# Keys that stay in PSUM until their norm is known, and an earlier product of the queries, in a hybrid encoder layer on 8 cores

## The chip, the cores and the metric

One Trainium2 chip, all 8 cores, each running the same program on its own data. The metric is device time in microseconds of the slowest core. The kernel before takes 502.78 us, the median of 3 runs (502.51 to 503.73).

The engines: TensorE (PE, its weight loads PEld) multiplies matrices out of SBUF into PSUM, which has 8 banks of 512 fp32 columns. VectorE (DVE), ScalarE (ACT) and GpSimd (POOL) do the rest. SyncE (SP) issues all transfers. Each engine has its own queue, worked off in order; semaphores tie them together.

## The reference

One encoder layer on two groups of tokens, 1024 ("prompt") and 256 ("sample"). What matters here is the head of the layer:

```
xn = rmsnorm(x);  proj = xn @ w_in          # 3*512 Hyena, 256 q latent, 128 kv latent, 32 rotary key
y_hyena = x0 * (long_conv(x1 * v) + bias)   # filters by a small sine network
q  = rmsnorm(q_lat) @ w_q_b                 # 8 heads x 96
kv = rmsnorm(kv_lat) @ w_kv_b               # 8 heads x (64 key + 64 value)
k  = concat(k_nope, k_rope)                 # 32 rotary columns, shared by the heads
q, k = rope(rmsnorm(q)), rope(rmsnorm(k))   # norm over the 96 columns of a head
x += concat(rmsnorm(y_hyena), rmsnorm(softmax(q k') v)) @ w_out
x += relu(rmsnorm(x) @ w_mlp1)^2 @ w_mlp2;  x += sigmoid(x @ w_gate) * rmsnorm(p @ w_ple)
```

## The kernel before

Each core makes the keys, values and the long convolution's spectra for all 1280 tokens (10 tiles of 128, `TT`), and everything else for its own 128 prompt and 32 sample tokens (`OP`, `OS`, together `TO` = 160). The stages, in the order of TensorE's queue:

1. The Hyena projections of all tokens (`shared_first`, `shared`, line 564), in split precision: high and low parts of x and of the weights, three products each. In between, the small network of the filters (line 528).
2. The kv latents of all tokens (`latent`), the gate of the own tokens (`own_gate`, line 713), the transposes of the normed latents (line 628), the query latent of the own tokens (`query_latent`, line 723).
3. The lag loop, blocks n = 0 to 12: the subject of the change.
4. Scores, softmax and values per head; the mixing layer; the two MLP layers in split precision (lines 918, 919); the gate and the result.

In block n of the lag loop TensorE's queue holds: the spectrum of the previous filter block (`filter_spectrum`, lines 675, 676, banks 1 and 2), the next filter block (`filter_block`, lines 641, 643, bank 0), keys and values of tile n together (`keys_values`, line 661, six products into banks 5 and 6, the 64 key and 64 value columns of a head side by side), the transposes of the scaled keys of tile n-2 in two halves of four heads (`turn_keys`, line 690, bank 7), and between the halves the spectrum of a segment of z (`z_spectrum`, lines 701, 702, banks 3 and 4). Blocks 2 and 5 also have the product of the queries (`queries`, line 759), first the prompt's then the sample's tokens, into banks 5 and 6. Keys and values end with block 9, block 10 has no segment, blocks 11 and 12 have the last two segments, and block 12 turns the queries.

The other queues of a block:

- ScalarE: multiplies the spectrum's sign in while evicting (`spectrum_out`), evicts turned keys (`keys_out`), evicts values and a raw copy of the keys (`values_out`, lines 1147, 1151), squares the raw keys, and one block later scales the 64 columns of each head by that head's factor `rk` (`key_nope`, line 1165, eight instructions). Then the decay of the next filter block.
- VectorE: sums the squares of the previous tile (`key_sums`), the filter block times its decay (`filter_block`), the segment's filter spectrum (`segment`), query steps in blocks 3 to 8, the complex products (`products`), and last the shared rotary key times `rk` for the previous tile (`key_norm`, line 1673).
- GpSimd: the power -1/2 that gives `rk` (line 1402), and three additions of the products to the accumulators `Y` (line 1405).

The own queries' latent is evicted with the token's factor `rxot`, squared and summed, normed on GpSimd and VectorE, turned on TensorE (line 746) and evicted as `qlT`; the queries' product follows in block 2. The order is written out by hand on each engine. TensorE's part of the loop's body ends so:

```
if n < TT:
    keys_values(n)
if 2 <= n <= TT + 1:
    turn_keys(n - 2, 0)
...
if n in QUERIES_AT:
    queries(QUERIES_AT.index(n))
```

Of the kernel before, what the change touches and what calls it, by code (L numbers as in the profile page):

```python
# [28 lines left out]
P = 128  # L29
# [42 lines left out]
QUERIES_AT = [2, 5]  # L72

# [23 lines left out]
def build(nc, A, OUT):  # L97
    with ExitStack() as ctx:
# [73 lines left out]
        kvb = [at(f"kvb{s}", KVR, 208256 + 640 * s) for s in range(2)]  # L172


        KT = at("KT", NH * T, 8192, parts=QK)
        kraw = [at(f"kraw{s}", HW, 49152 + 2048 * s) for s in range(2)]
# [27 lines left out]
        qlat = at("qlat", 2 * QL, 79872)  # L204
# [3 lines left out]
        qlsq = at("qlsq", QL, 57344)  # L208
# [83 lines left out]
        def hidden_halves(m, half):  # L292
# [35 lines left out]
        kvp_mm, v_ev, k_ev, k_sq, kms_ready, rk_ready, kf_done, ktr_mm, kt_ev, v_ones = [  # L328
            sem(n) for n in ("kvp_mm", "v_ev", "k_ev", "k_sq", "kms_ready", "rk_ready", "kf_done",
# [5 lines left out]
        ql_mm, ql_ev, ql_sq, ql_ms, ql_pow, ql_norm, qlt_mm, qlt_ev, qp_mm, q_ev, q_sq, q_red, q_step, qf_done, qtr_mm, qt_ev = [  # L335
            sem(n) for n in ("ql_mm", "ql_ev", "ql_sq", "ql_ms", "ql_pow", "ql_norm", "qlt_mm", "qlt_ev", "qp_mm", "q_ev",
# [178 lines left out]
        def _(pe):  # L515
# [130 lines left out]
            def keys_values(t):  # L646

                if t == 0:
# [4 lines left out]
                    pe.wait_ge(ql_ev, 1)  # L653
                else:
                    pe.wait_ge(v_ev, t)
                    pe.wait_ge(k_ev, t)
                    pe.wait_ge(q_ev, sum(t > n for n in QUERIES_AT))
                high, low = cols(kvnT, t, P), cols(kvlo, t, KVR)[:, 0:KVL]
                for x, w in ((high, wkvh), (high, wkvl), (low, wkvh)):
                    for n in range(2):  # L660
                        ins = mm(bank(5 + n), x, cols(w, n, BANK), start=x is high and w is wkvh, stop=x is low,
                                 skip_group_check=True)
                ins.then_inc(kvp_mm, 1)

            def filter_spectrum(n):

                pe.wait_ge(kb_mul, n + 1)
                if n == 0:
                    pe.wait_ge(rows_in, 112)
# [8 lines left out]
            def turn_keys(t, g):  # L678
# [3 lines left out]
                else:  # L682
# [4 lines left out]
                    else:  # L687
                        pe.wait_ge(ql_ev, 2)
# [4 lines left out]
            def z_spectrum(s):  # L693
# [3 lines left out]
                else:  # L697
                    pe.wait_ge(x0_ev, 8)
                    pe.wait_ge(qlt_ev, 2)
# [16 lines left out]
            def query_latent():  # L716
# [4 lines left out]
                for s, (a, n) in enumerate(((0, OP), (OP, OS))):  # L721
                    for k in range(KD):
                        ins = mm(bank(6 + s, QL)[0:n, :], cols(xow, k, XO)[:, a:a + n], cols(wql, k, QL),
                                 start=k == 0, stop=k == KD - 1)
                    ins.then_inc(ql_mm, 1)
# [15 lines left out]
            def turn_query_latent():  # L741

                pe.wait_ge(ql_norm, 2)
                for s, (a, n) in enumerate(((0, OP), (OP, OS))):
                    for k in range(2):
                        ins = nc.tensor.transpose(bank(3)[:, k * TO + a:k * TO + a + n],
                                                  qlat[0:n, s * QL + k * P:s * QL + k * P + P], ident[0:n, 0:n])
                ins.then_inc(qlt_mm, 1)

            def queries(s):  # L750

                a, n = ((0, OP), (OP, OS))[s]
                pe.wait_ge(wqb_in, 16)

                pe.wait_ge(k_ev, QUERIES_AT[s] + 1)
                pe.wait_ge(v_ev, QUERIES_AT[s] + 1)
                for c, w in ((0, BANK), (BANK, NH * QK - BANK)):
                    for k in range(2):
                        ins = mm(ps[0:n, 5 * BANK + c:5 * BANK + c + w], qlT[:, k * TO + a:k * TO + a + n],
# [3 lines left out]
            def turn_queries():  # L763
# [4 lines left out]
                pe.wait_ge(k_ev, TT)  # L768
# [202 lines left out]

            shared_first({0: lambda: (filter_layer(0, 0), filter_layer(0, 1)), 1: lambda: filter_layer(0, 2)})
# [14 lines left out]
            for n in range(NB + 1):  # L987
# [10 lines left out]
                if n == 1:  # L998
# [1078 lines left out]
```

## Time and profile before

| | |
|---|---|
| median of the runs | 502.78 us |
| profiled execution, own time | 502.97 us |
| its span (slowest core, 7) | 501.2 us (497.8 to 501.2 over the cores) |
| TensorE busy | 476.6 us, 95% |
| VectorE, ScalarE, GpSimd busy | 336.5 (67%), 265.5 (53%), 111.2 us (22%) |
| DMA | 67.53 MB, 135 GB/s on average |

The span runs from the first to the last instruction of a core. Busy shares are averages over stages with different limits, so a stage is read by itself. L564 is line 564 of the kernel. A row of the timeline has the start, the time from the first start to the last end, engine, line, operation, output and inputs with sizes, and the number of instructions; square brackets hold the idle time before it and what ended that. An fp32 product is shown as two instructions. Matmul ends are modelled, so starts are the safer reading.

### The profile page before, as it was taken

Reading aid. Unit: us, or ns where it says so; the run is one execution under the profiler, and the core shown is the slowest. Engines: PE = TensorE matmul, PEld = TensorE weight load, DVE = VectorE, ACT = ScalarE, POOL = GpSimd, SP = SyncE. Lnnn points to the kernel's source line nnn. Section 1 sums busy time; section 2 is a strip of 40 time slices with the busy share of each in tenths; the row PEclk is TensorE's granted clock in tenths of the full one; section 3 lists DMA queues with packets and bytes.
Section 4 is the critical chain, followed back from the end, with each engine's and each line's share of the span. In section 5 each row is a group of like instructions: output and inputs, shape, how many; then the busy total and the mean of one; then the engine's idle time right before and its main releaser. Section 6 shows DMA issues by size and latency. Waiting matters only on the chain. (4 is left out here: it accounts for less than half of the span.)

```text
span 501.2 us, 7350 instructions; the slowest of 8 cores (497.8 to 501.2 us)
## 1 busy us (share of the span) xinstructions
PE 476.6 (95%) x2906; PEld 404.3 (81%) x2906; DVE 336.5 (67%) x407; ACT 265.5 (53%) x452; POOL 111.2 (22%) x79
## 2 busy tenths in 40 slices
PE   0999999999999999999979999999999999999996
PEld 0688687888899955545445899999999999999995
DVE  2470588836344338899985566665999987676765
ACT  3595643422224489888765022253666666555553
POOL 0000130000000144879794410031322222000000
PEclk9998999999999999999998999988999999999998
DMA  8989711202042200000002910309786897878701
GB/s 211 320 289 270 207 43 43 95 1 84 1 119 92 90 1 0 1 1 1 1 0 72 314 49 2 127 1 287 261 271 214 268 298 260 254 255 264 242 29 52
DMA packets 19270, 67.53 MB, mean 135 GB/s; under 512 B 2594, under 2 KB 3587, under 8 KB 18980
## 3 DMA queue, kind: packets, MB, share of 16 engines
q1 hardware_dynamic: 19236, 67.06, 42.7%
q8 instruction: 23, 0.38, 0.3%
q14 instruction: 11, 0.09, 0.1%
HBM read 66.40 MB, written 0.66 MB: 134 GB/s over the span
## 5 line engine op out<-in xcount | busy, mean ns | idle before, releaser
L1480 DVE TENSOR_TENSOR wsl<-ring,wsh 128x1024 fp32r<-128x1024 f32 x69 | 90.8, 1337 | 22.8 <-ACT wsh L1244 22.5
L1244 ACT ACTIVATE wsh<-ring 128x1024 fp32r<-128x1024 f32 x69 | 72.8, 1058 | 37.3 <-PE ps L919 37.3
L918 PE MATMUL ps<-xwp,wsh 128*128 128x320 f32 x256 | 66.4, 347 | 0.0
L918 PE MATMUL ps<-hidp,wsh 128*128 128x320 f32 x256 | 66.1, 346 | 0.0
L564 PE MATMUL ps<-XH,wh 128*128 128x512 f32 (+1 forms) x192 | 51.6, 378 | 12.3 <-ACT wh L1076 11.5
L919 PE MATMUL ps<-xwp,wsl 128*128 128x160 f32 x256 | 60.4, 236 | 0.0
L919 PE MATMUL ps<-hidp,wsl 128*128 128x160 f32 x256 | 60.4, 236 | 0.0
L1405 POOL TENSOR_TENSOR Y<-Y,prod 128x512 f32<-128x512 f32 (+1 forms) x30 | 48.8, 1639 | 18.4 <-DVE prod L1480 16.9
L564 PEld LDWEIGHTS ps<-XH,wh 128*128 128x128 f32 x192 | 33.1, 196 | 21.2 <-issue 15.1
L564 PE MATMUL ps<-XL,wh 128*128 128x512 f32 (+1 forms) x192 | 49.4, 367 | 0.0
L564 PE MATMUL ps<-XH,wl 128*128 128x512 f32 (+1 forms) x192 | 48.9, 364 | 0.0
L919 PEld LDWEIGHTS ps<-xwp,wsl 128*128 128x128 f32 x256 | 48.9, 191 | 0.0
L919 PEld LDWEIGHTS ps<-hidp,wsl 128*128 128x128 f32 x256 | 48.9, 191 | 0.0
L918 PEld LDWEIGHTS ps<-xwp,wsh 128*128 128x128 f32 x256 | 48.0, 188 | 0.0
L918 PEld LDWEIGHTS ps<-hidp,wsh 128*128 128x128 f32 x256 | 48.0, 188 | 0.0
L564 PEld LDWEIGHTS ps<-XL,wh 128*128 128x128 f32 x192 | 33.1, 196 | 5.9
L564 PEld LDWEIGHTS ps<-XH,wl 128*128 128x128 f32 x192 | 32.8, 194 | 5.8
L1405 POOL TENSOR_TENSOR hidp<-hq,hidp 128x480 fp32r<-128x480 f32 (+1 forms) x11 | 18.1, 1641 | 47.2 <-ACT hidp L1358 47.2
L1480 DVE TENSOR_TENSOR prod<-ps,turned 128x1024 f32<-128x1024 f32 x20 | 23.5, 1216 | 2.9 <-PE ps L702 2.6
L1480 DVE TENSOR_TENSOR uraw<-ps,RX 128x1024 f32<-128x1024 f32 (+1 forms) x12 | 9.3, 820 | 22.9 <-PE ps L564 22.4
L1402 POOL TENSOR_TENSOR kvr<-kvms,half 128x10 f32<-128x10 f32 x1 | 2.0, 1970 | 102.3 <-DVE kvms L1486 102.3
L1232 ACT ACTIVATE PT<-ps 128x1024 f32<-128x1024 f32 x8 | 8.2, 1024 | 28.8 <-PE ps L844 28.8
(243 smaller groups left out, 954.1 us busy)
## 6 DMA issues: line engine op xcount, KB each, us to landing
ring<-ring SPq DMA_DIRECT2D x81, 512.0 KB, 5.4
xraw<-xT SPq DMA_DIRECT2D x8, 640.0 KB, 12.1
xtok<-xtok SPq DMA_DIRECT2D x10, 512.0 KB, 6.8
ring<-wz SPq DMA_DIRECT2D x8, 512.0 KB, 9.3
early<-ring SPq DMA_DIRECT2D x3, 512.0 KB, 5.8
wql<-wql SPq DMA_DIRECT2D x1, 1024.0 KB, 5.8
plew<-plew SPq DMA_DIRECT2D x1, 1024.0 KB, 13.6
fmask<-mask SPq DMA_DIRECT2D x2, 384.0 KB, 11.7
```

The source lines that it names most:

```text
L564: ins = mm(acc(i)[:, a:a + n], cols(w[i % 3], k, P), x[:, k * T + a:k * T + a + n], start=k == 0 and w is wh and x is XH, stop=k == KD - 1 ...
L918: mm(out, cols(wsh[i % SPLIT], k, P), moving, start=k0 + k == 0, stop=k0 + k == last)
L919: ins = mm(out[:, 0:TO], cols(wsl[i % SPLIT], k, P), moving[:, 0:TO], start=False, stop=k0 + k == last, skip_group_check=True)
L1232: fn(PT[h % 2][:, :], ps[:, b * BANK:(b + 2) * BANK], ACT.Exp).then_inc(s_exp, 1)
L1244: fn(wsh[i % SPLIT][:, :], raw_tile(r)[:, :], ACT.Copy).then_inc(ws_hi, 1)
L1402: G.tensor_tensor(out, x, exponent, ALU.pow).then_inc(done, 1)
L1405: return G.tensor_tensor(out, a, b, op)
L1480: return V_.tensor_tensor(out, a, b, op)
```

## The change

- The key and value columns of the kv weights are stored apart. `keys` (three products into bank 5 or 6) and `value_rows` (three into the other) take the place of `keys_values`; the banks swap from tile to tile, and the values go last in the block.
- The raw copy of the keys goes. ScalarE squares the keys out of PSUM, VectorE sums them in the same block, GpSimd raises them to -1/2, and VectorE's new `key_straight` writes the 512 key columns scaled from PSUM to `kf`. ScalarE's `key_rotated` scales the 32 rotary columns instead of the 64 others, a block later.
- The query latent is computed turned (weights stationary, 160 tokens streaming), evicted without its token's factor, and squared; four sums on TensorE with a column of ones give the mean square. The factors are multiplied into the queries' norm. The four transposes go.
- Both `queries` products move into block 0, ahead of the first spectrum, into banks 3 and 4 and banks 1 and 2; ScalarE copies them out there. Their squares, sums, norm and rotation stay where they were.
- GpSimd clears a tile `warm`, and TensorE begins with 14 products on it (`warm_up`).

```diff
+QUERY_BANK = [3, 1]
 # tensor
+            def warm_up():
+                pe.wait_ge(const_ready, 2)
+                for n in range(14):
+                    mm(bank(7, 2 * KVR), warm[:, 0:P], warm[:, :], start=True, stop=True)
-            def keys_values(t):
+            def latents_by(t, b, half, done):
+                high, low = cols(kvnT, t, P), cols(kvlo, t, KVR)[:, 0:KVL]
+                for x, w in ((high, wkvh), (high, wkvl), (low, wkvh)):
+                    ins = mm(bank(b), x, cols(w, half, BANK), start=x is high and w is wkvh, stop=x is low)
+                ins.then_inc(done, 1)
+            def keys(t):
...
+                    pe.wait_ge(v_ev, t)
+                latents_by(t, 5 + t % 2, 0, kk_mm)
+            def value_rows(t):
...
+                    pe.wait_ge(kn_done, t)
+                latents_by(t, 6 - t % 2, 1, kvp_mm)
 query_latent
-                for s, (a, n) in enumerate(((0, OP), (OP, OS))):
+                for m in range(2):
                     for k in range(KD):
...
+                        ins = mm(cols(bank(6), m, TO), wql[:, k * QL + m * P:k * QL + m * P + P], cols(xow, k, XO)[:, 0:TO],
+                                 start=m == 0 and k == 0, stop=k == KD - 1, skip_group_check=True)
+            def query_latent_sums():
+                pe.wait_ge(ql_sq, 1)
...
+                        ins = mm(bank(7)[0:n, s:s + 1], qlsq[:, k * TO + a:k * TO + a + n], ones[:, 0:1],
+                                 start=s == 0 and k == 0, stop=k == 1, skip_group_check=True)
 loop
                 if n < TT:
-                    keys_values(n)
+                    keys(n)
+                if n == 0:
+                    queries(0)
+                    queries(1)
+                    query_latent_sums()
...
+                if n < TT:
+                    value_rows(n)
 # scalar
+            def key_square(t):
+                act.wait_ge(kk_mm, t + 1)
...
+                fn(ksq[:, :], bank(5 + t % 2), ACT.Square).then_inc(k_sq, 1)
+            def key_rotated(t):
...
+                    ins = fn(kf[t % 2][:, h * QK + NOPE:(h + 1) * QK], kvt[:, t * KVR + KVL:(t + 1) * KVR], ACT.Identity,
+                             scale=rk[:, t * NH + h:t * NH + h + 1])
 loop
+                if 1 <= n <= TT:
+                    values_out(n - 1)
                 if n:
                     spectrum_out(n - 1)
+                if n < TT:
+                    key_square(n)
+                if n == 0:
+                    query_out(0)
+                    query_out(1)
 # vector
-            def key_norm(t):
+            def key_straight(t):
...
+                r = cols(rk, t, NH).unsqueeze(2).broadcast_to([P, NH, NOPE])
+                tt(heads(kf[t % 2], QK)[:, :, 0:NOPE], heads(bank(5 + t % 2), NOPE), r, ALU.mult).then_inc(kn_done, 1)
 loop
-                if 1 <= n <= TT:
-                    key_sums(n - 1)
                 if n < NB:
                     filter_block(n)
                 if seg_at(n) is not None:
                     segment(seg_at(n))
+                if n < TT:
+                    key_sums(n)
...
                     products(seg_at(n))
-                if 1 <= n <= TT:
-                    key_norm(n - 1)
...
+                if n < TT:
+                    key_straight(n)
```

## Rows read from the trace of the kernel before

**Rows 1.** TensorE's waits, whole span: who waited for whom, us in total, times, longest.
```profile
PE ps L564 <- ACT wh L1076: 11.5, 1, 11.5
PE ps L690 <- DVE kf L1480: 2.9, 4, 1.0
PE ps L690 <- ACT KT L1186: 1.3, 1, 1.3
```

**Rows 2.** Windows: length, busy us of PE, PEld, DVE, ACT, POOL; granted clock, DMA share, GB/s.
```profile
33.00:47.00 14.00, 14.00 (x66) 12.14 (x65) 2.92 (x3) 8.44 (x14) 0.00 (x0) 0.81 0.91 267
206.75:213.84 7.09, 7.09 (x28) 3.78 (x27) 7.05 (x8) 6.53 (x17) 6.59 (x5) 1.00 0.01 2
181.84:274.61 92.77, 88.26 (x301) 44.81 (x301) 76.73 (x98) 74.17 (x177) 67.14 (x45) 0.98 0.03 8
262.60:266.00 3.40, 3.40 (x6) 1.29 (x4) 0.42 (x1) 2.30 (x9) 1.07 (x1) 0.51 0.00 0
```

**Rows 3.** Timeline of TensorE in the lag loop.
```profile
197.02 2.82 PE L759 MATMUL ps<-wqb,qlT 128*128 128x512 f32 x8
199.67 1.02 PE L675 MATMUL ps<-kb,dft 128*128 128x512 f32 x2
...
202.67 0.72 PE L661 MATMUL ps<-wkvh,kvnT 128*128 128x512 f32 x2
...
204.16 0.60 PE L690 MATMUL ps<-ident,kf 128*96 128x128 f32 x4
...
206.31 0.60 PE L690 MATMUL ps<-ident,kf 128*96 128x128 f32 x4
206.75 1.02 PE L675 MATMUL ps<-kb,dft 128*128 128x512 f32 x2
...
213.84 1.02 PE L675 MATMUL ps<-kb,dft 128*128 128x512 f32 x2
...
224.72 1.12 PE L675 MATMUL ps<-kb,dft 128*128 128x512 f32 x2
...
238.96 1.09 PE L675 MATMUL ps<-kb,dft 128*128 128x512 f32 x2
...
269.61 1.02 PE L675 MATMUL ps<-kb,dft 128*128 128x512 f32 x2
...
274.61 3.66 PE L809 MATMUL ps<-qT,KT 96*128 96x32 f32 x32
```

**Rows 4.** Timeline of VectorE, just before and in the loop.
```profile
178.83 0.68 DVE L1480 TENSOR_TENSOR brow<-fbias,brow 1x512 fp32r<-1x512 f32 x1 [0.54 <-ACT brow L1138]
...
190.68 0.43 DVE L1480 TENSOR_TENSOR kf<-kvt,rk 128x256 f32<-128x256 f32 x1 [1.17 <-POOL rk L1402]
...
208.78 1.75 DVE L1480 TENSOR_TENSOR kf<-kvt,rk 128x256 f32<-128x256 f32 x1
...
211.63 0.68 DVE L1480 TENSOR_TENSOR kb<-ps,dec 128x512 f32<-128x512 f32 x1
```

**Rows 5.** Timeline of GpSimd around the same block.
```profile
207.88 5.04 POOL L1405 TENSOR_TENSOR Y<-Y,prod 128x1024 f32<-128x1024 f32 x3 [0.36 <-DVE prod L1480]
212.89 1.64 POOL L1402 TENSOR_TENSOR rk<-kss,half 128x8 f32<-128x8 f32 x1
```

**Rows 6.** Timeline of TensorE from the gate to the first filter block.
```profile
164.11 9.11 PE L713 MATMUL ps<-xow,ring 128*128 128x164 f32 x64
...
174.72 7.19 PE L723 MATMUL ps<-wql,xow 128*128 128x256 f32 x32
181.84 1.12 PE L641 MATMUL ps<-w,hst 128*128 128x512 f32 x2
```

**Rows 7.** Timeline of TensorE at the start.
```profile
11.52 1.40 PE L564 MATMUL ps<-XH,wh 128*128 128x512 f32 x3 [11.52 <-ACT wh L1076]
...
17.62 1.93 PE L528 MATMUL ps<-feat,fw 33*64 33x512 f32 x4
19.47 0.85 PE L564 MATMUL ps<-XH,wh 128*128 128x512 f32 x3
```

**Rows 8.** Timeline of VectorE at the start.
```profile
15.50 1.55 DVE L1483 SCALAR_TENSOR_TENSOR XL<-xraw,prm,XH 128x1280 fp32r<-128x1280 f32 x1 [1.17 <-ACT XH L1064]
```

More of the change, by code:

```diff
@@ L172, in build @@
         kvb = [at(f"kvb{s}", KVR, 208256 + 640 * s) for s in range(2)]
+        warm = at("warm", 2 * KVR, 208256)
         KT = at("KT", NH * T, 8192, parts=QK)
-        kraw = [at(f"kraw{s}", HW, 49152 + 2048 * s) for s in range(2)]
         turned = [at(f"turned{s}", 2 * HW, 57344 + 4096 * s) for s in range(2)]
@@ L652, in keys_values @@
                     pe.wait_ge(x0_ev, 8)
-                    pe.wait_ge(ql_ev, 1)
                 else:
                     pe.wait_ge(v_ev, t)
[L656 to L663, printed above, removed]
+                latents_by(t, 5 + t % 2, 0, kk_mm)
+            def value_rows(t):
+                if t == 0:
+                    pe.wait_ge(ql_sq, 1)
+                    pe.wait_ge(qlt_ev, 2)
+                else:
+                    pe.wait_ge(kn_done, t)
+                latents_by(t, 6 - t % 2, 1, kvp_mm)
             def filter_spectrum(n):
@@ L668, in filter_spectrum @@
                 if n == 0:
+                    pe.wait_ge(q_ev, 2)
                     pe.wait_ge(rows_in, 112)
@@ L767, in turn_queries @@
                 pe.wait_ge(v_ev, TT)
-                pe.wait_ge(k_ev, TT)
+                pe.wait_ge(kn_done, TT)
                 for h in range(NH):
@@ L1003, in _ @@
                     turn_keys(n - 2, 1)
-                if n in QUERIES_AT:
-                    queries(QUERIES_AT.index(n))
+                if n < TT:
+                    value_rows(n)
             sample_scores()
@@ L1164, in key_nope @@
                 for h in range(NH):
-                    ins = fn(kf[t % 2][:, h * QK:h * QK + NOPE], cols(kraw[t % 2], h, NOPE), ACT.Identity,
+                    ins = fn(kf[t % 2][:, h * QK + NOPE:(h + 1) * QK], kvt[:, t * KVR + KVL:(t + 1) * KVR], ACT.Identity,
                              scale=rk[:, t * NH + h:t * NH + h + 1])
-                ins.then_inc(kn_done, 1)
+                ins.then_inc(kf_done, 1)
             def spectrum_out(n):
@@ L1423, in _ @@
             G.memset(half[:, :], -0.5).then_inc(const_ready, 1)
+            G.memset(warm[:, :], 0.0).then_inc(const_ready, 1)
             pool.wait_ge(const_ready, 1)
@@ L1435, in _ @@
             pool.wait_ge(ring_used, R_X0 + CT)
-            pool.wait_ge(ql_mm, 2)
+            pool.wait_ge(ql_mm, 1)
             for v in (VP, VS):
@@ L1440, in _ @@
                 G.memset(Y[part][:, :], 0.0).then_inc(v_ones, 1)
-            for s, n in enumerate((OP, OS)):
-                pool.wait_ge(ql_ms, s + 1)
-                power(qr[0:n, s:s + 1], qms[0:n, s:s + 1], half[0:n, 0:1], ql_pow)
             for n in range(NB + 1):
-                if 1 <= n <= TT:
-                    pool.wait_ge(kms_ready, n)
-                    power(cols(rk, n - 1, NH), cols(kss, n - 1, NH), half[:, 0:NH], rk_ready)
+                if n < TT:
+                    pool.wait_ge(kms_ready, n + 1)
+                    power(cols(rk, n, NH), cols(kss, n, NH), half[:, 0:NH], rk_ready)
+                if n == 0:
+                    for s, rows in enumerate((OP, OS)):
+                        pool.wait_ge(ql_ms, s + 1)
+                        power(qr[0:rows, s:s + 1], qms[0:rows, s:s + 1], half[0:rows, 0:1], ql_pow)
                 if n - 1 in QUERIES_AT:
@@ L1697, in query_latent, with query_scale @@
                 n = (OP, OS)[s]
-                dve.wait_ge(ql_sq, s + 1)
+                dve.wait_ge(qlt_mm, 1)
+                r = rxot[0:n, s:s + 1]
+                ts(qss[0:n, s:s + 1], bank(7)[0:n, s:s + 1], r, r, ALU.mult, ALU.mult).then_inc(q_red, 1)
+                dve.wait_ge(q_red, s + 1)
                 mean_eps(qms[0:n, s:s + 1], qss[0:n, s:s + 1], QL).then_inc(ql_ms, 1)
+            def query_scale(s):
+                n = (OP, OS)[s]
+                q = qr[0:n, s:s + 1]
                 dve.wait_ge(ql_pow, s + 1)
-                q = cols(qlat, s, QL)[0:n, :]
-                V_.tensor_scalar(q, q, qr[0:n, s:s + 1], None, ALU.mult).then_inc(ql_norm, 1)
+                tt(q, q, rxot[0:n, s:s + 1], ALU.mult).then_inc(ql_norm, 1)
             def query_sums(s):
```

91 lines of the change are left out of this document (36 added, 55 removed).

## The prediction

> **What bounds the kernel now.** I read the page first: TensorE is busy for 95% of the span, in nearly every slice, so the question in each stage is whether TensorE has something to do and at which clock, not how busy the others are. Then TensorE's waits [rows 1]: the longest one inside the kernel's body is line 690, the transposes of the scaled keys. They wait four times, 2.9 us in all, for VectorE's write of `kf` (the rotary part, `key_norm`), and once, 1.3 us, for ScalarE's eviction of the previous half. All of it lies in the lag blocks, so I cut that stretch out with the windows [rows 2]: from 181.84 to 274.61 us, 92.77 us, TensorE works 88.26 us, the three other engines 67 to 77 us each. Inside it are also 3.4 us at a granted clock of 0.51, that is at 1.2 GHz, right after the longest waits. A single block, 206.75 to 213.84, shows how little room there is [rows 2]: VectorE 7.05, ScalarE 6.53, GpSimd 6.59 of 7.09 us. TensorE sets the block's length, and any extra delay on the others turns into a wait.
>
> What the disturbed blocks lose is best read from start to start [rows 3]. An undisturbed block takes 206.75 - 199.67 = 7.08 us, and the next one 7.09. `queries` for one token group adds 199.67 - 197.02 = 2.65. Block 5 takes 224.72 - 213.84 = 10.88, so it loses 10.88 - 7.08 - 2.65 = 1.15. Blocks 8 to 11 take 269.61 - 238.96 = 30.65. Two of these four are whole blocks (14.16). Block 11 has no keys and values, whose six products take 204.16 - 202.67 = 1.49, so it should need 5.59. Block 10 has no segment either: from the keys to the second transposes is 206.31 - 202.67 = 3.64, of which one set of transposes, 206.75 - 206.31 = 0.44, remains, so it should need 7.08 - 3.64 + 0.44 = 3.88. Together 23.63, so 7.02 are lost. The loop as a whole loses 1.15 + 7.02 = 8.2 us. (The 4.5 us idle in rows 2, 1.7 us for the half clock, and some 2 us of restarts that the waits table doesn't count.)
>
> **The change, part by part.**
>
> *Keys and values.* TensorE runs the same six products per block, in two groups of three, each into its own bank. ScalarE loses one 512-column copy (`kraw`) and its eight scaled copies get half as wide. VectorE's `key_norm`, 256 columns from two SBUF operands, becomes `key_straight`, 512 columns with one operand in PSUM. The old one took 1.75 us in the loop while GpSimd was adding, and 0.43 outside [rows 4, 5]. The nearest row to the new one is `kb<-ps,dec`, 512 columns, PSUM and SBUF: 0.68, and that in the middle of GpSimd's additions [rows 4, 5]. Bounds 0.68 and 1.75; I take 0.68. So VectorE's 7.05 us per block fall to about 6.0.
>
> The order matters more than the 1.1 us. Today `key_norm` of tile t is the last VectorE work of block t+1, and the transposes want it in block t+2: that is the wait of rows 1. In the new order the sum, the power and the scaling of tile t all lie in block t, one block earlier, and ScalarE's rotary part in block t+1 comes well ahead of the transposes. So the four VectorE waits go. What is late next: (a) the second half's transposes of block 10, which run behind ScalarE's eviction with no segment between them; the 1.3 us wait shrinks, since `spectrum_out` still stands in front of the eviction but no copies do; I leave 0.7. (b) The new wait of `value_rows` for `kn_done`: it stands at the end of TensorE's block, and behind it is queued the next block's spectrum. From the keys' product to the next block's value product TensorE has 7.08 us and its own way from there, about 9.7 us. The chain over the other engines is a square, a sum, a power of 1.64 [rows 5], two products of some 2.4 together and the scaling of 0.68: I make it 5 to 6 us. Margin about 4 us. (c) VectorE's query steps, which used to have the queries' 2.65 us in two blocks to themselves: now the blocks stay at 7.1 us, and VectorE has 6.0 plus 1 to 2 us of query work in blocks 3 to 8; it falls behind by up to 2 us and catches up in the last blocks. TensorE lets it lag by about that. I allow 1.0 us. The loop: -8.2 + 0.7 + 1.0 = -6.5; bounds -8.2 and 0. The half clock goes with its cause: it fell right behind the 1.3 us wait of block 10, where TensorE had waited twice in a few microseconds [rows 1].
>
> *Where the queries' product went.* It keeps its 2 x 2.65 us and moves ahead of the first spectrum. It needs the latent's evictions, 640 columns from PSUM, an estimate of 0.9 us from the 512-column PSUM read of rows 4; the first filter block and the first keys cover that. Without the cover it costs at most that 0.9 once. Its weights' load is issued while the gate's products run, as before. The four small sums that replace the four transposes of the latent are taken as equal. SP's later loads stay tied to the loop's last events and move with them.
>
> *The latent.* Today 16 + 16 matrix products stream 256 columns each, one set for 128 tokens and one for 32: 7.19 us in rows 6, 174.72 to 181.84 = 7.12. New are 16 products of 160 columns. The nearest row is the gate's [rows 6]: 32 products (two instructions each) of 164 columns in 9.11 us, 0.285 each; 160 columns make 0.278, times 16 = 4.5. So TensorE would be free at 179.2, 2.6 us earlier. But the first filter block also needs `brow`, which VectorE ends at 178.83 + 0.68 = 179.51 [rows 4], unchanged. So 181.84 becomes 179.6: -2.25. Bounds: -2.6 and, if weight loads bind, about -1.
>
> *The warm-up.* Fourteen products of 128x320 on zeros before the first data. TensorE starts at 11.52, when the first weights are converted, and its first group of three takes 1.40 us against 0.85 at 19.47 [rows 7]: it begins at the lower level, 1.2 GHz, and has risen to 2.4 GHz by the time of rows 7's second line (the granted-clock column doesn't show that part). With warm-up the six groups of the first row tile, some 0.6 us each, end near 15.0 instead of 17.6. The filter layer takes 1.93 [rows 7], to 16.9; the second row tile then waits for its low part, ready at 15.50 + 1.55 = 17.05 [rows 8]. It starts at 17.05 instead of 19.47: -2.4. From there on to the latents TensorE waits in no row of over a microsecond [rows 1], and the other engines' early chains start from TensorE's results, so it is carried. Does the warm-up itself fit? 320 columns of four passes are 0.53 us at 2.4 GHz and 1.07 at 1.2; with 4 to 5 slow ones it takes about 10 us, from 1.3 to 11.3. Bounds: -2.5 and +0.7 (ends late).
>
> A rule that speaks against it: the Trainium skill, "TensorE: Matmul & The Clock Gate", Part 1, says that a peak-current limiter takes a die to 13/16 of the clock soon after three of its cores run dense products, and holds it while the load lasts, though zeros don't trip it. The granted 0.81 from 33 to 47 us is that figure [rows 2], but the dense block at 206.75 has 1.00, so here it let go. By this rule alone the time saved at the start would partly be run at 0.81.
>
> **The sum.** -2.4 - 2.25 - 6.5 = -11.2 us on 502.97, the profiled execution's own time (span 501.2 and 1.8 around it): 491.8. That execution lies 0.2 above the median 502.78, so 491.6.
>
> **Rivals.**
> 1. *The warm-up gives nothing* (clock falls back, or the limit of 33 to 47 us grows by as much): 491.6 + 2.4 = 494.0. For it: cores start at different times, and the one with the last data decides. Against it: idle time between warm-up and first product is only some 0.2 us. Chance 0.13.
> 2. *VectorE and GpSimd become the bound of the middle blocks.* Query steps with two SBUF operands fall into GpSimd's additions; each can lose 1.75 - 0.43 = 1.3 us as `key_norm` did [rows 4]. Four norm steps make 5.2, less the 1.0 allowed: +4.2, 495.8. For it: 7.05 and 6.59 of 7.09 us are full. Against it: `key_norm`'s own 1.3 per block goes. Chance 0.16.
>
> The Trainium skill, "SBUF — State Buffer", Who interferes with whom, has the lock behind this: a VectorE instruction with two SBUF inputs is blocked by a GpSimd instruction that reads SBUF, one with a PSUM input isn't. Rows 4 agree with both halves.
>
> 3. *A further stretch at 0.81* as long as the one of 33 to 47 us: 14.0 x 0.19 = +2.7, 494.3. For it: TensorE gets denser. Against it: dense blocks run at 1.00. Chance 0.05.
> 4. *Slower: the keys' bank is held too long.* `key_straight` waits for GpSimd's power, the power stands behind the previous block's additions, and `value_rows` waits for `key_straight`. It decides once GpSimd lags by more than the margin of about 4 us, which one group of additions (5.04) exceeds. Then a block follows the serial chain additions 5.04, power 1.64, scaling 0.68 and the products' 2.4 = 9.8, so 2.7 more than 7.1 in eight blocks: +21.6 against a loop that keeps its other gains: 491.6 + 21.6 = 513. For it: GpSimd has 6.7 of 7.1 us per block, plus a power of 1.6 in two blocks. Against it: GpSimd's lag then is near 1.2 us per query power and shrinks by 0.4 per block. Chance 0.05.
> 5. *The waits go elsewhere whole*, the loop keeps its 92.8 us: 491.6 + 6.5 = 498.1. Against it: the wait's cause is named in rows 1 and moved by a block. Chance 0.04.
>
> **How the numbers follow.** The forecast has the remaining 0.57; its own range, 489.8 (nothing lost in the loop, -8.2) to 493.5. For 8 in 10, from 489.5 up through rivals 1 to 3: to 497. I can tell no change from one within 0.3%, 1.5 us. The forecast and rivals 1, 2, 3 and 5 are faster by more (0.95), rival 4 is slower; for what I haven't seen I move some: faster 0.91, same 0.04, slower 0.05.
>
> **What would show it.** Start: the first product still near 11.5 us, its group at 0.8 instead of 1.4 us, the second row tile near 17.05. Latent: 4.5 us, first filter block at about 177.2 (179.6 less the 2.4). Loop: 86 us long instead of 92.8, from the first filter block to the sample's scores; no wait of the key transposes for VectorE; no stretch at 0.5 in it; `kf<-ps,rk` at 0.7 us. I am wrong if value products wait for `kf` in most blocks, if the first group still takes 1.4 us, or if VectorE's query steps stretch to over 2 us.

## The result: 497.68 us, where 491.6 was predicted

Four runs of the changed kernel have a median of 497.68 us, beside 502.74 for the kernel before. (One of the four, of 546.08 us, ran with a clock of 0.85 to 0.91 on the cores of one die; the other three took 496.93, 497.35 and 498.0, median 497.35, and the ratio of 0.989, 0.987 to 0.9912, goes by them alone.) The kernel is faster, by 5.1 us by the first median and 5.4 by the second, where 11.2 were forecast, and either median lies above the range of 489.5 to 497.0. A later series of eleven runs of the kernel before and six of the changed one gave 502.19 and 496.26 us, ratio 0.9892 (0.9869 to 0.9916).

I read the profiled execution of after (498.0 us, slowest core 6 with a span of 496.2 us) stage by stage, from TensorE's starts, against core 7 of before.

| stage | before, us | after, us | difference | predicted |
|---|---|---|---|---|
| start to the third filter group | 48.90 | 46.30 | -2.60 | -2.4 |
| from there to the gate | 115.21 | 116.78 | +1.57 | 0 |
| gate to first filter block | 17.73 | 15.55 | -2.18 | -2.25 |
| lag loop, to the sample's scores | 92.77 | 90.29 | -2.48 | -6.5 |
| sample's scores to the inverse | 8.69 | 11.95 | +3.26 | 0 |
| mixing to the MLP | 20.16 | 17.55 | -2.61 | 0 |

Other stages differ by less than 0.1. The first row only looks right: 1.65 of its 2.60 us are a stretch at a granted clock of 0.81 that before had from 33 to 47 us [rows 2] and this execution has not; the same holds for the -2.61 of the mixing, where before has 0.82 on average from 330 to 345 us. The +1.57 is on core 6 alone (115.3 to 115.7 on the others): ScalarE waited 1.4 us for a load of `xtok`.

TensorE's timeline of after, with the answers to [rows 3, 6, 7] (start, us, engine, line, operation):

```profile
1.20 10.26 PE L573 MATMUL ps<-warm 128*128 128x320 f32 x28 [1.20 <-POOL warm L1435]
11.80 0.82 PE L564 MATMUL ps<-XH,wh 128*128 128x512 f32 x3 [0.34 <-ACT wh L1092]
...
16.67 1.93 PE L528 MATMUL ps<-feat,fw 33*64 33x512 f32 x4 [1.12 <-DMA fw<-fw]
18.53 0.86 PE L564 MATMUL ps<-XH,wh 128*128 128x512 f32 x3
...
173.68 4.51 PE L737 MATMUL ps<-xow,wql 128*128 128x160 f32 x32
178.63 1.10 PE L647 MATMUL ps<-w,hst 128*128 128x512 f32 x2 [0.43 <-DVE brow L1493]
...
258.20 1.02 PE L690 MATMUL ps<-kb,dft 128*128 128x512 f32 x2
...
268.92 3.67 PE L822 MATMUL ps<-qT,KT 96*128 96x32 f32 x32
272.41 3.76 PE L812 MATMUL ps<-qT,KT 96*128 96x128 f32 x16
```

The first group takes 0.82 instead of 1.40 us, and the latent 4.51 instead of 7.19, both as forecast. But the filter layer waits for a load until 16.67, so the second row tile starts at 18.53, not 17.05: 0.94 us earlier than before, not 2.4.

The windows of after (length, busy PE, PEld, DVE, ACT, POOL, granted clock, DMA share, GB/s), for [rows 2]:

```profile
178.63:268.92 90.29, 86.77 (x304) 44.37 (x305) 72.20 (x104) 64.75 (x165) 67.06 (x45) 1.00 0.03 9
206.34:213.44 7.10, 7.10 (x27) 3.78 (x26) 6.86 (x10) 5.80 (x16) 6.96 (x5) 1.00 0.00 1
213.44:221.54 8.10, 7.54 (x26) 3.71 (x25) 7.73 (x11) 4.97 (x14) 6.18 (x5) 1.00 0.00 0
236.96:245.88 8.92, 7.54 (x26) 3.70 (x25) 8.55 (x10) 5.66 (x17) 6.80 (x5) 1.00 0.01 2
272.41:279.46 7.05, 7.05 (x36) 7.05 (x36) 2.89 (x6) 0.00 (x0) 2.92 (x3) 0.52 0.92 298
33.00:47.00 14.00, 14.00 (x71) 11.56 (x70) 1.95 (x2) 10.05 (x16) 0.00 (x0) 1.00 1.02 303
```

Block 4 (second line) still has its 7.1 us. From 213.44 on the blocks take 8.10, 7.67, 7.75, 8.92 and 7.33: 4.3 us over five times 7.09. The loop runs at full clock now. In the scores behind it the clock falls to half (fifth line), which costs 3.26 us on three of the eight cores and 1.63 on one; in before it cost 1.63 on two cores and nothing on core 7.

TensorE's waits of after answer [rows 1] (who for whom, us in total, times, longest), and one row of ScalarE's stands under them:

```profile
PE ps L705 <- ACT KT L1199: 2.4, 5, 0.8
PE ps L528 <- DMA fw<-fw: 1.1, 1, 1.1
PE ps L715 <- DVE prod L1493: 1.0, 1, 1.0
...
ACT turned L1189 <- DVE prod L1493: 10.9, 5, 3.3
```

No transpose waits for VectorE's `kf` any more, and no value product waits for it either. What TensorE waits for is ScalarE's eviction of the keys, ScalarE waits 10.9 us for its buffer `turned`, and that is held by VectorE's products: VectorE is late. Its timeline in one block, and the small operation of the next four:

```profile
211.45 0.67 DVE L1653 TENSOR_REDUCE kss<-ksq 128x8 f32<-128x512 f32 x1
212.16 1.35 DVE L1499 TENSOR_SCALAR kss<-kss,krss 128x8 f32<-128x8 f32 x1
213.43 0.22 DVE L1738 TENSOR_SCALAR qhr<-qhr,qr 128x8 f32<-128x8 f32 x1
213.68 0.96 DVE L1493 TENSOR_TENSOR qf<-qf,qhr 128x768 f32<-128x768 f32 x1
214.67 0.96 DVE L1493 TENSOR_TENSOR qf<-qf,qnw 128x768 f32<-128x768 f32 x1
215.55 2.35 DVE L1493 TENSOR_TENSOR prod<-ps,turned 128x1024 f32<-128x1024 f32 x2
217.81 0.68 DVE L1493 TENSOR_TENSOR kf<-ps,rk 128x512 f32<-128x512 f32 x1
...
221.21 0.75 DVE L1499 TENSOR_SCALAR kss<-kss,krss 128x8 f32<-128x8 f32 x1
...
228.88 0.76 DVE L1499 TENSOR_SCALAR kss<-kss,krss 128x8 f32<-128x8 f32 x1
...
236.76 1.25 DVE L1738 TENSOR_SCALAR qhr<-qhr,qr 32x8 f32<-32x8 f32 x1
...
245.55 1.06 DVE L1499 TENSOR_SCALAR kss<-kss,krss 128x8 f32<-128x8 f32 x1
```

and GpSimd's beside it, for [rows 5]:

```profile
208.46 5.02 POOL L1416 TENSOR_TENSOR Y<-Y,prod 128x1024 f32<-128x1024 f32 x3
213.59 1.65 POOL L1413 TENSOR_TENSOR rk<-kss,half 128x8 f32<-128x8 f32 x1
216.91 5.02 POOL L1416 TENSOR_TENSOR Y<-Y,prod 128x1024 f32<-128x1024 f32 x3 [1.67 <-DVE prod L1493]
```

`kf` costs 0.68 as taken. The small `kss` operation takes 0.23 us in block 0 and 1.35 here. It ends (213.51) as GpSimd's additions end (213.48), and so it does in the next five blocks, or the small `qhr` operation in its place. I call this wait a hold: over their 0.23 and 0.22 us the five operations shown lose 4.0 us together. Behind it stand two query steps, then the first product, and GpSimd idles 1.67 us for that.

### The profile page after: what moved, and what is told of

The parts are those of the page before. It is cut to its first block, busy times and chain, and to the rows that moved or that the text cites. A ratio compares the mean times of both kernels' runs of the same rounds, so it can differ in the third digit from the quotient of the medians.

```text
span 496.2 us, 7395 instructions; the slowest of 8 cores (489.9 to 496.2 us)
## 1 busy us (share of the span) xinstructions
PE 479.8 (97%) x2938; PEld 407.3 (82%) x2938; DVE 331.6 (67%) x413; ACT 255.7 (52%) x437; POOL 111.7 (23%) x80
## 4 chain that ended last, share of the span: by engine, by line
PE 74%; DVE 9%; ACT 6%; DMA 6%; issue 2%; SPq 1%; POOL 1%; ACTq 0%; DVEq 0%; POOLq 0%
PE ps L931 21%; PE ps L564 10%; PE ps L932 8%; DMA xtok<-xtok 4%; PE ps L812 4%; PE ps L905 4%; PE ps L879 3%; PE ps L625 3%; PE ps L656 3%; DMA fw<-fw 2%; PE ps L691 2%; PE ps L690 2%; PE ps L647 2%; PE ps L705 2%; DVE zc L1496 1%
## 5 line engine op out<-in xcount | busy, mean ns | idle before, releaser
L564 PE MATMUL ps<-XH,wh 128*128 128x512 f32 (+1 forms) x192 | 49.9, 368 | 1.2 <-DVE uraw L1493 0.8
L564 PE MATMUL ps<-XH,wl 128*128 128x512 f32 (+1 forms) x192 | 47.8, 357 | 0.0
L564 PE MATMUL ps<-XL,wh 128*128 128x512 f32 (+1 forms) x192 | 47.8, 357 | 0.0
L564 PEld LDWEIGHTS ps<-XH,wh 128*128 128x128 f32 x192 | 31.8, 188 | 10.4 <-issue 4.4
L564 PEld LDWEIGHTS ps<-XH,wl 128*128 128x128 f32 x192 | 31.8, 188 | 5.7
L564 PEld LDWEIGHTS ps<-XL,wh 128*128 128x128 f32 x192 | 31.8, 188 | 5.6
## 6 DMA issues: line engine op xcount, KB each, us to landing
fmask<-mask SPq DMA_DIRECT2D x2, 384.0 KB, 12.4
```

The lines of the kernel that those rows point to most:

```text
L564: ins = mm(acc(i)[:, a:a + n], cols(w[i % 3], k, P), x[:, k * T + a:k * T + a + n], start=k == 0 and w is wh and x is XH, stop=k == KD - 1 ...
```

## Experiments

Lengths of the lag loop, from the first filter block to the sample's scores, each on a core whose clock held inside it (on such cores of one execution it agrees within 0.25 us). Only before has its 3.4 us at half clock inside on every core. The changed kernel's loop was run twice more, and was 90.30 to 90.44 us on all cores:

| kernel | loop, us | | kernel | loop, us |
|---|---|---|---|---|
| before | 92.77 | | first product ahead | 90.78 |
| after | 90.29 | | spread, product ahead | 90.04 |
| third `turned` buffer | 89.99 | | spread later | 88.63 |
| query steps cut (light) | 86.73 | | later, product ahead | 89.28 |
| small operation off VectorE | 90.05 | | that, third buffer | 88.56 |
| query steps spread | 90.36 | | additions cut (shortadds) | 86.85 |
| | | | query steps early (best) | 86.93 |

**The warm-up and the 0.81.** The kernel before once more, before with the warm-up alone, and after without it.

> The kernel before once more, for its profile on the chip and at the time of the other runs. Theory A (the stretches at a granted clock of 0.81 belong to the old program): most cores show 0.81 for about 14 us from 33 us and again from 331 us, 5.3 us together, as in its first profile. Rival B (they belong to the chip or the moment): none or other ones. Either way the lag loop lasts 92.8 us on every core, with one stretch at half clock in it.

> The kernel before with the 14 warm-up products alone. Theory A1 (the warm-up gains by the higher clock of the first row tile, capped by the arrival of the filter network's inputs, and has nothing to do with the 0.81 stretches): second row tile 1 to 1.5 us earlier, stretches at 0.81 still there, about -1.2 us. Rival A2 (with a start that is not from cold the 0.81 stretches fall away): no stretch at 0.81, about -1.2 - 5.3 = -6.5 us. My forecast of 2.4 us for the warm-up would be a third: -2.4 us.

```diff
+            warm_up()          # into the kernel before, with GpSimd's memset of warm
             shared_first(...)
```

> The changed kernel without its warm-up. A1: about +1.2 us against the changed kernel's 497.7 us, no stretch at 0.81 as in its profile. A2: the 0.81 stretches come back, 497.7 + 1.2 + 5.3 = 504 us. The lag loop stays at 90.3 us in both.

```diff
-            warm_up()          # out of the kernel after
```

The control took 507.12 us; in it and in both others the stretches at 0.81 are there, with 12.4 to 14.5 us lost on each core of die 0 and 5.7 on die 1 (the length of each stretch times what is missing from 1.00). So the missing ones in the first profile of after belong to that execution and not to the change. The warm-up alone gave a ratio of 0.9978 (0.9949 to 1.0007): no gain that can be told, though the interval still holds the 2.4 us. On two cores of die 1 without a new fall of the clock, the way from the first products to the third filter group shortens from 36.4 to 36.9 us to 35.65 and 35.86; on cores 3, 5 and 6 TensorE waits warm for the filter's load, and the clock falls behind that wait. The timeline of before with warm-up, core 5:

```profile
16.93 1.93 PE L529 MATMUL ps<-feat,fw 33*64 33x512 f32 x4 [1.38 <-DMA fw<-fw]
18.79 0.85 PE L565 MATMUL ps<-XH,wh 128*128 128x512 f32 x3
...
20.27 1.27 PE L565 MATMUL ps<-XH,wl 128*128 128x512 f32 x3
```

A group of 0.75 takes 1.27 there: the way to the third filter group is 38.2 us on that core, and the warm-up's gain is gone. After without the warm-up has a median of 504.46 us and a ratio of 0.9927 (0.9883 to 0.997) to before beside it, so a gain clear of the noise stands without the warm-up.

**ScalarE's buffer, or VectorE.** A third `turned`.

> The changed kernel with a third buffer for the filter's spectrum, so that ScalarE's eviction of a spectrum waits for the products of three segments back, not two. Theory T1 (the loop lost its gain because ScalarE stands at that wait, up to 3.3 us, with the eviction of the turned keys queued behind it): the five waits of the key transposes for ScalarE, 2.4 us, and the 1 us behind go; loop 90.3 to about 87 us, time about 494. Rival T2 (VectorE's own work in blocks 4 to 8, 41 us against TensorE's 35, is the bound, and the buffer only hands the wait on): waits move to the segment's spectrum and the products, loop 89 us or more, time 496 or more.

```diff
-turned = [... for s in range(2)]    if s >= 2: act.wait_ge(prod_done, 2 * (s - 1))
+turned = [... for s in range(3)]    if s >= 3: act.wait_ge(prod_done, 2 * (s - 2))
```

The loop fell by 0.3 us only. ScalarE's wait is handed on: now TensorE's transform waits four times, 2.6 us, for VectorE's products. The buffer is not the cause.

**VectorE's query steps, the small operation, and the places.**

> The changed kernel with VectorE's four query steps (two multiplications by norm and weight, four of the rotation) cut to the first of 8 heads, same order and semaphores; the other heads' queries are left unscaled and unturned, so this is no full computation. Theory T2 (VectorE's own work per block exceeds TensorE's 7.08 us in blocks 4 to 8, so the lag loop lasts as long as VectorE's sum): blocks 4, 5, 7 and 8 lose about 1.8, 1.1, 1.7 and 1.1 us of VectorE work, the excess of 4.3 us over these blocks falls to about 0.9, and the stretch from the first filter block to the sample scores falls from 90.29 to 86.5 to 87.5 us. Theory T3 (the blocked small operation beside GpSimd's additions alone is the excess): it stays above 88.5 us, as the blocked operations are all still there. If neither bounds it (a wait elsewhere): 90.0 to 90.4.

```diff
-                tt(q, q, r.unsqueeze(2)..., ALU.mult)      # and likewise the weight and the rotation
+                tt(q[:, 0:1, :], q[:, 0:1, :], r[:, 0:1]..., ALU.mult)
```

> The changed kernel with VectorE's small operation that adds the rotated part's sum to the keys' sums (0.23 us alone, up to 1.35 us beside GpSimd's additions) taken from VectorE; GpSimd adds it (128x8) ahead of the power, and the factor of the mean goes into the queries' scale. T3 (this operation is blocked while GpSimd adds, and what it loses is part of VectorE's excess): VectorE's 4.3 us of excess in blocks 4 to 9 shrink by about 2.5 us, the loop stretch falls from 90.29 to 87.3 to 88.5 us, the run by about 2 to 3 us against the changed kernel. Rival (the time of it is only queueing that the next operation would have had anyway, or the next small operation is blocked in its place): the loop stays at 89.8 to 90.5. Rival on the other side (GpSimd's extra operation makes the reciprocal root late): VectorE's wait for rk appears, and the loop grows over 90.5.

```diff
 # vector, key_sums
-                ts(k, k, krss[:, t:t + 1], 1.0 / QK, ALU.add, ALU.mult).then_inc(kms_ready, 1)
 # gpsimd, ahead of the power
+                    add(cols(kss, n, NH), cols(kss, n, NH), krss[:, n:n + 1].broadcast_to([P, NH])).then_inc(kms_ready, 1)
```

> The changed kernel with the query steps on VectorE spread so that each block from 2 to 9 has only one (sums in 2 and 3, multiplication by the norm in 4 and 7, by the weight in 5 and 8, rotation in 6 and 9) instead of two multiplications in 4 and 7. All the work is kept. T2: no block's VectorE sum is above about 7.0 to 7.9 us (base 5.6, at most 1.4 of query step, 0.2 to 1.1 of the blocked operation), so the loop falls from 90.29 to 87.5 to 89 us. If VectorE's total work and not its place counts, it stays at 90.0 to 90.4, as nothing is taken away.

```diff
-QUERIES_AT = [2, 5]
+QUERIES_AT = [1, 2]
+                if n in (4, 7): query_norm(n // 7)
+                if n in (5, 8): query_weight(n // 8)
+                if n in (6, 9): query_rotation(n // 9)
```

Cutting the steps gave 86.73, as T2 expected, and the holds stayed: the small operation still takes 0.75 to 1.36 us in blocks 4 to 8 of that kernel. T2's forecast for the spread missed: no block has more than one step, and the loop is 90.36 (a second cause in that kernel comes below). T3's missed too: with the small operation gone the loop is 90.05. VectorE's timeline in that kernel shows why:

```profile
209.73 0.67 DVE L1738 TENSOR_SCALAR qhr<-qhr,qr 128x8 f32<-128x8 f32 x1
210.43 2.00 DVE L1495 TENSOR_TENSOR qf<-qf,qhr 128x768 f32<-128x768 f32 x1
212.47 0.96 DVE L1495 TENSOR_TENSOR qf<-qf,qnw 128x768 f32<-128x768 f32 x1
```

The next operations are held in its place: `qf<-qf,qhr` takes 2.00 instead of 0.96, with GpSimd's additions ending at 211.6. GpSimd has its small addition and its power beside VectorE's two multiplications there:

```profile
211.57 0.92 POOL L1416 TENSOR_TENSOR kss<-kss,krss 128x8 f32<-128x8 f32 x1
212.57 2.36 POOL L1413 TENSOR_TENSOR rk<-kss,half 128x8 f32<-128x8 f32 x1
```

They take 0.20 and 1.65 where no such operation of VectorE runs, so the hold goes both ways, and this kernel did not only take an operation away. The hold isn't a cost of one operation. It is a point at which VectorE meets GpSimd, and whatever stands there pays.

The Trainium skill, "SBUF — State Buffer", Who interferes with whom, says that VectorE shares its second pair of SBUF ports with GpSimd, that an instruction with two SBUF inputs, or a `tensor_scalar` in a two-port mode, is blocked until GpSimd's instruction is through, and that a `tensor_reduce` is not. These rows agree: the small `tensor_scalar` and the two-input multiplication are held, and the reduce stays at 0.67 beside the additions.

**The ring (T4).** From this I read a ring that the blocks follow: additions 5.02, 0.1, the end of the held operation, the query step (0.95 to 2.1), the first product 1.2, which alone lets the next additions start. Starts of the additions in after: 208.46, 216.91, 224.58, 232.94, 241.25, 249.21, that is 8.45, 7.67, 8.36, 8.31 and 7.96 us against TensorE's 7.09. (The 8.36 is GpSimd's own: additions and two powers, 5.02 + 2 x 1.64.) The windows allow a plainer reading beside it: VectorE's own operations, their holds counted in, fill 7.73 of 8.10 us and 8.55 of 8.92, so VectorE is at its limit in these blocks. First, the order:

> The kernel with the query steps spread one to a block, and in each block the first of the two products put ahead of the keys' sums instead of behind the query steps; the second stays behind them. Same work on every engine. Theory T4 (a ring through GpSimd: the first small operation of VectorE between two SBUF tiles starts no sooner than GpSimd's three additions end, the query step follows it, then the first product, and only that lets GpSimd's next 5.02 us of additions start; 5.02 + 0.1 + 0.25 + step of 0.95 to 2.1 + 1.2 is the 7.4 to 8.5 us that blocks 4 to 9 show): with the first product done before, GpSimd goes from its reciprocal root (1.65 us) straight to the additions, the ring is 5.02 + 0.1 + 0.25 + 1.65 = 7.0 us, under TensorE's 7.08, and the loop falls from 90.3 to 86.0 to 87.3 us. Theory T2 (VectorE's own sum in these blocks): no operation left VectorE, so 89.9 to 90.4. Rival (the first product waits for TensorE's transform and holds up the keys' sums behind it): over 90.5.

> The changed kernel with only the first product put ahead of the keys' sums, the query steps where they were (two multiplications, 2.1 us, in blocks 4 and 7). T4: the additions can start 1.9 us after the last ones ended, the second multiplication starts 1.4 us after and is done at 2.4 us, or is held up; loop 86.3 to 88.5 us. T2: 89.9 to 90.4.

```diff
                     segment(seg_at(n))
+                    products(seg_at(n), (0,))
                 if n < TT:
                     key_sums(n)
...
-                    products(seg_at(n))
+                    products(seg_at(n), (1,))
```

Both missed: 90.04 and 90.78. GpSimd's idle time fell to at most 0.70 us in the first of them, and there its additions start 8.36 us apart once, with two powers between, and then 6.72 to 7.77 apart: the ring is shorter and the loop hardly is. VectorE's busy time in the loop fell as well, from 72.2 us in after to 69.2, so the plainer reading doesn't account for this kernel either. It has new waits (TensorE's, core 5):

```profile
PE ps L705 <- ACT KT L1199: 1.8, 4, 0.8
PE ps L656 <- ACT VP L1162: 1.6, 2, 1.0
```

ScalarE's early squares make it late for the values of blocks 2 and 3. So four more, with the squares late again, and one in which GpSimd's additions are cut and nothing else.

> The changed kernel with GpSimd's three additions of each lag block cut to a quarter of their columns (three quarters of the convolution's sums are left out); VectorE's and ScalarE's work and all waits as they were. T4 (the ring through GpSimd sets the period of blocks 4 to 9): the additions take about 1.3 us instead of 5.02, the small operation is no longer held, the ring is 3 to 4 us shorter than TensorE's block, and the loop falls from 90.3 to 86.3 to 87.8 us, VectorE's own sum of 7.8 us in blocks 4 and 7 being what is left. T2 (VectorE's own work with the held operation counted at its own 0.23 us was already too long): at least 89.5 us.

```diff
-add(out[:, :], out[:, :], prod[:, 0:2 * HW])
+add(out[:, 0:HW // 2], out[:, 0:HW // 2], prod[:, 0:HW // 2])     # and the two others to HW // 4
```

> The query steps one to a block but later than in the spread kernel, so that ScalarE's squares stay in block 2 (and 6): sums in 3 and 7, norm in 4 and 8, weight in 5 and 9, rotation in 6 and 10; products behind them as in the changed kernel. T4: the ring of each of blocks 4 to 9 is 5.02 + 0.1 + 0.25 + 1.0 to 1.4 + 1.2 = 7.5 to 7.9 us, the loop 88.3 to 90.0 us. T5 (ScalarE's squares in blocks 1 and 2, its fullest, cost the spread kernels 1.6 to 2 us, and the ring only the rest): 87.5 to 88.5 us.

> The same places of the query steps, and the first product put ahead of the keys' sums. T4 with T5: the ring is 7.0 us except in the two blocks with a second reciprocal root (8.4 us), no TensorE wait for ScalarE's value eviction in blocks 2 and 3: the loop 86.3 to 87.6 us, the run about 3 us under the changed kernel's. If the first product ahead gains nothing (T4 wrong): as after_late, 88 to 90 us.

> The same with a third buffer for ScalarE's spectra. If what is left of the loop's excess is ScalarE waiting for that buffer: 0.5 to 1.5 us less than with two, 85.5 to 87.0 us; if the ring or VectorE: the same within 0.3 us.

Shortening GpSimd's additions alone brings the loop to 86.85, with every query step still on VectorE (three quarters of the sums are left out). The timeline of VectorE there:

```profile
210.16 0.23 DVE L1499 TENSOR_SCALAR kss<-kss,krss 128x8 f32<-128x8 f32 x1
210.30 0.23 DVE L1738 TENSOR_SCALAR qhr<-qhr,qr 128x8 f32<-128x8 f32 x1
210.56 0.96 DVE L1493 TENSOR_TENSOR qf<-qf,qhr 128x768 f32<-128x768 f32 x1
```

The holds are gone and the steps keep their time; with the steps cut it was the other way round. Neither lengthens the loop by much alone, both together by some 3.5 us. So VectorE's query steps and GpSimd's additions make the loss between them: that is shown from both sides. Whether the period is the ring's sum, or VectorE's own operations plus their holds, these two kernels don't tell, as both cuts shorten both.

T2, whose number after_order had met, expected at least 89.5 here; without the holds in its sum it falls. The late places give 88.63, within T4's range, just over T5's 88.5, and within the 87.5 to 89 that T2 had given for one step to a block: 1.7 us of the spread kernel's loop were ScalarE's early squares, so the spread kernel was no test of T2. The product ahead of the sums gains nothing there either (89.28), so that part of T4's remedy is wrong. The third buffer takes 0.7 off (88.56), so ScalarE's buffer has a part in those kernels. One more thing is in the trace of the kernel with 89.28 and not in that of after: VectorE's product waits for GpSimd's additions twice, 1.5 us in all, as the earlier product finds its buffer still in use. What share of the loop that is, and what else holds those kernels, stays open.

**The scores' half clock.**

> The changed kernel with the 16 sample-score products (32 columns each) taken two by two between the 8 score products (128 columns) of the first head, where they ran all ahead of them. Theory H1 (the clock falls to its half in the scores because of the run of short products): on cores that had a half-clock stretch there the stage from sample scores to inverse falls from 11.95 or 10.32 us to about 8.7 us, with a granted clock of 1.0. Theory H2 (the fall belongs to the moment or to the chip's other work, not to the order): the stage stays at 10.3 to 11.9 us on some cores. On cores without the fall the stage was 8.69 us and stays within 0.3 us of it.

```diff
-            sample_scores(); scores(0)
+            first_scores()      # two of the 32-column products, then one of 128 columns, eight times
```

H1 fell: the clock falls all the same, and stays down longer; the stage takes 10.96 to 13.15 us on the eight cores. The windows of that kernel, core 4:

```profile
270.00:273.00 3.00, 3.00 (x30) 3.00 (x28) 0.43 (x1) 0.00 (x0) 2.86 (x2) 1.00 1.02 289
273.00:276.00 3.00, 2.73 (x13) 2.43 (x13) 2.02 (x6) 0.00 (x0) 1.41 (x2) 0.51 0.98 307
...
285.00:288.00 3.00, 3.00 (x14) 2.64 (x14) 0.56 (x2) 0.64 (x1) 0.00 (x0) 0.50 0.00 0
```

It took 504.27 us. What makes the clock fall in the scores stays open; the lengthening in the other kernels is 0, 1.63 or 3.26 us by core. The control of before had 1.63 of it on five cores, and before with the warm-up 3.26 on two, so the changed loop is not what brings it.

**A version that beats both.** The query steps out of the ring, with all the work kept: VectorE multiplies the weight in as it takes the queries from PSUM in block 0, where it idled 4.45 us; squares and sums follow before GpSimd's first additions, and so do GpSimd's two powers for the queries.

> The changed kernel with the query steps mostly out of the ring: the weight is multiplied in as VectorE takes the queries from PSUM in block 0 (in place of ScalarE's copy), ScalarE's squares and VectorE's sums follow in blocks 0 and 1, before GpSimd's first additions; of the steps left the multiplication by the norm stands in blocks 2 and 6, the rotation in 4 and 10. All the work is kept. T4 (the ring through GpSimd): only blocks 4 and 6 have a step of 1.2 to 1.35 us in the ring, as most blocks have 7.0 us without one; the loop falls from 90.3 to 86.5 to 87.6 us, the run by 2.5 to 3.5 us against the changed kernel. If ScalarE's or VectorE's extra work in blocks 0 and 1 makes TensorE wait there, 88 to 89 us.

```diff
 # vector: n == 0: query_out(1), query_out(0); n == 1: both query_scale, query_sums; norm in 2 and 6; rotation in 4 and 10
+            def query_out(s):
+                tt(heads(qf[s], QK)[0:n], heads(ps[:, b * BANK:b * BANK + NH * QK], QK)[0:n],
+                   qnw[0:n, :]..., ALU.mult).then_inc(q_ev, 1)
 # scalar: squares from PSUM, no copy
+                fn(qsq[s][0:n, :], ps[0:n, b * BANK:b * BANK + NH * QK], ACT.Square).then_inc(q_sq, 1)
```

The loop is 86.87 to 86.93 us on all eight cores. The run takes 493.33 us, ratio 0.9823 (0.981 to 0.9836); after in the same series 496.26. GpSimd's timeline:

```profile
205.96 5.04 POOL L1410 TENSOR_TENSOR Y<-Y,prod 128x1024 f32<-128x1024 f32 x3
211.11 1.65 POOL L1407 TENSOR_TENSOR rk<-kss,half 128x8 f32<-128x8 f32 x1
213.66 5.04 POOL L1410 TENSOR_TENSOR Y<-Y,prod 128x1024 f32<-128x1024 f32 x3 [0.90 <-DVE prod L1485]
```

From these additions to the next, block 4 with the rotation takes 213.66 - 205.96 = 7.70 us and block 6 with the norm 7.52; the others 6.6 to 6.9. VectorE's small operation on the same core is held as before:

```profile
203.50 0.77 DVE L1491 TENSOR_SCALAR kss<-kss,krss 128x8 f32<-128x8 f32 x1
...
209.84 1.19 DVE L1491 TENSOR_SCALAR kss<-kss,krss 128x8 f32<-128x8 f32 x1
```

So the holds are still there; behind most of them no step stands now, and the loop is short.

## Why the prediction was wrong

*The direction* was right, and so was what the change takes away: the four waits of [rows 1] for `kf` are gone, the new wait of `value_rows` never ends last, and no half clock is left in the loop. The account of what comes in their place was not.

*The step that failed is (c) of the loop.* The prediction let VectorE lag "by up to 2 us" and allowed 1.0 us for its query steps. The loop came out at -2.5 in place of -6.5, 4.0 worse: blocks 5 to 9 lost 4.3 us where (c) allowed 1.0, and blocks 10 and 11 some 1.2 (4.99 and 5.73 us for 3.88 and 5.59) where (a) left 0.7. The sum in (c) took VectorE's operations at their own time (6.0 plus 1 to 2 us against TensorE's 7.1) and held that the loss beside GpSimd's additions goes with `key_norm`. It stayed: the holds in these blocks come to 4.0 us, and the query steps stand behind them, ahead of the product that GpSimd's next additions wait for. With the steps cut or moved, or the holds gone (light, best, shortadds), the loop is 86.7 to 86.9, close to the 86.3 that -6.5 meant. The sum 5.02 + 0.1 + 2.1 + 1.2 fits the longest blocks, but as the rule of the period it is argued and not shown: the kernels with the product ahead don't obey it.

*Rival 2* named the engines and, by luck, nearly the size (+4.2, measured +4.0), at a chance of 0.16, but another operation: it let each query step with two SBUF operands lose 1.3 us. In after those keep 0.95 to 0.96; the small `tensor_scalar` ahead of them takes the hold, and the loss is that they come only then. [Rows 4] showed the hold on `key_norm`, and I reasoned that it would go with that operation. It moved to the next one.

*The warm-up* was sized at -2.4 and gives 0.94 in this profile, and 0.5 to 1.2 on the two cores of the timed pair on which the clock held. Step by step: the first group at 0.82 came; the claim that the second row tile then waits only for its low part (17.05) missed the filter's own load, which lands at 16.67 and adds the layer's 1.93 behind it. The rows of before gave no reading of when that load would come to be awaited, and none of them was taken from the DMA rows. Rival 1 (no gain) fits the timed pair, whose interval doesn't exclude the forecast either.

*The latent* was right in each term: 4.51 for 4.5, then 0.43 of waiting for `brow`, -2.18 for -2.25.

*Not in the sum:* on core 6 +3.26 in the scores, +1.57 for a late load, and -4.3 from the missing stretches at 0.81. They nearly cancel. Rival 3 (a further stretch at 0.81) didn't come; where both kernels ran in turn later, their clocks were about the same. That the time came out only 0.7 us over the range is in part the luck of these terms.

The limiter rule of the Trainium skill that the prediction weighed ("TensorE: Matmul & The Clock Gate", Part 1) is not what decided here: 0.81 came in stretches of 3.7 to 27.5 us and went again with TensorE as dense (14.00 of 14.00 us busy at 0.81, 7.09 of 7.09 at 1.00 in [rows 2]), and in the first profile of after it didn't come at all.

## What to carry to other kernels

Where two engines share a buffer or a port, don't stop at the busy sums: count what each operation takes beside the other engine, write down what must end before that engine may start, all the way round, and compare both with the bound's period. Then test it, as such a sum can fit the rows and still not be the bound. A hold that a row shows on one operation belongs to its place beside the other engine; when that operation goes, ask which one stands there next. A warm-up is worth no more than the next thing that isn't there yet, and a clock that is up may fall again behind the next wait.

## What was not expected of the hardware

- A 128x8 `tensor_scalar` of 0.23 us takes 1.35 beside GpSimd's additions, an operation on PSUM none longer (0.68 in and out of them).
- On some cores the wait for the filter's load behind the warm-up was followed by products at half clock (a group of 0.75 us took 1.27), on others it wasn't.
- The changed kernel lost 4.4 to 5.7 us per core at 0.81 in one execution and nothing in two others.
- The hold goes both ways: beside VectorE's multiplications of two SBUF tiles GpSimd's 128x8 addition takes 0.92 instead of 0.20 us.
